# Feed-forward and key/value products on the unnormalised residual, the token's factor applied at the evacuation

### Which function is being tuned?

```python
# h: residual after the convolution module, (tokens, 1024)
xn = rmsnorm(h, norm_ffn[0])
h = h + swiglu(xn, ffn_w_gate[0], ffn_w_up[0], ffn_w_down[0])   # silu(xn @ gate) * (xn @ up) @ down, 2816 wide
kv = rmsnorm(h, norm_kv) @ w_kv                                  # 1024 -> 6 slots x 4 heads x 64
# rmsnorm(h, g) = h * g / sqrt(mean(h * h over channels) + eps)
```

### What does the change do?

Feed-forward: VectorE multiplies each chunk of the residual by the norm weight alone, right after the residual is made, and the gate and up products run on that. The squares (now on ScalarE), their sums, the last block projection and the transposes for the convolution's rows are put between the four chains of the first unit. VectorE multiplies the gate and up products by the token's factor as it takes them out of PSUM; silu then runs in SBUF. ScalarE issues its list of transfers after the first silu, not before the norm. Key/value product: VectorE adds the residual chunk by chunk, ScalarE multiplies each chunk by the norm weight, the first group of products runs on these, and sums and bias tables follow that group. Three small matmuls turn the token's factor into a column, with which ScalarE scales at the evacuation.

```diff
 # ScalarE
             act.wait_ge(sem("pw2_mm"), 4)
-            for dst, name in [(ohs, "oh_smp"), ...
...
-            norm(1)
             hidden_act(NB - 1)
-            tails_out(0)
-            tails_out(1)
-            blocks_out(NB - 1)
-            tails_out(2)
+            act.wait_ge(sem("norm_out"), 2 * KD)
+            for c in (slice(0, KD // 2), slice(KD // 2, KD)):
+                sc.activation(xnT[:, c, :], hT[:, c, :], ACT.Square).then_inc(sem("norm_sq"), 1)
+            blocks_out(NB - 1)
+            norm(1, 6)
+            for j in range(3):
                 act.wait_ge(sem("convo_mm"), j + 1)
...
             for u in range(11):
-                act.wait_ge(slot_used, START["ffn"] + 2 * u + 2)
-                if u >= 2:
-                    act.wait_ge(sem("ffn_ev"), u - 1)
-                bk = 4 * (u % 2)
-                sc.activation(e0[:, u % 2], ps[:, bk:bk + 2, 0:T], ACT.Silu).then_inc(sem("gate_act"), 1)
+                act.wait_ge(sem("pw1_scaled"), 8 + 2 * u + 1)
+                sc.activation(e0[:, u % 2], e0[:, u % 2], ACT.Silu).then_inc(sem("gate_act"), 1)
+                if u == 0:
+                    for dst, name in [(ohs, "oh_smp"), ...
...
-            norm(2)
+            for c in range(KD):
+                act.wait_ge(sem("h_ready"), c + 1)
+                sc.activation(xnT[:, c, :], hT[:, c, :], ACT.Copy, scale=vec[:, KVN + c:KVN + c + 1]).then_inc(sem("norm_out"), 1)
+            for c in (slice(0, KD // 2), slice(KD // 2, KD)):
+                sc.activation(acc[:, c, :], hT[:, c, :], ACT.Square).then_inc(sem("norm_sq"), 1)
+            norm(2, 7)
...
+            act.wait_ge(sem("rk_mm"), 1)
+            sc.activation(rk[:, 0:2], ps[:, 7, 420:422], ACT.Copy)
+            link(sc.activation(rk[0:TSN, 2:3], ps[0:TSN, 7, 422:423], ACT.Copy))
             for j in range(6):
...
-                sc.activation(kv[:, 0:2, j * KVC:(j + 1) * KVC], ps[:, bk:bk + 2, 0:KVC], ACT.Copy)
+                for t in range(2):
+                    sc.activation(kv[:, t, own], ps[:, bk + t, 0:KVC], ACT.Copy, scale=rk[:, t:t + 1])
                 for r in range(4):
...
-                ins.then_inc(sem("kv_ev"), 1)
+                link(ins)
+                sc.activation(kv[0:TSN, 2, own], kv[0:TSN, 2, own], ACT.Copy, scale=rk[0:TSN, 2:3]).then_inc(sem("kv_ev"), 1)
 # VectorE
                 link(ins)
-            norm(1, acc)
+                for c in (2 * j, 2 * j + 1):
+                    v.tensor_scalar(acc[:, c, :], hT[:, c, :], vec[:, FFN0 + c:FFN0 + c + 1], None, ALU.mult)\
+                     .then_inc(sem("norm_out"), 1)
+            dve.wait_ge(sem("norm_root"), 2)
+            link(v.reciprocal(rstd, rstd))
             for u in range(11):
+                e, bk, own = e0[:, u % 2], 4 * (u % 2), Hf[:, 2 * u:2 * u + 2, :]
+                dve.wait_ge(slot_used, START["ffn"] + 2 * u + 2)
+                v.tensor_tensor(e, ps[:, bk:bk + 2, 0:T], pair, ALU.mult).then_inc(sem("pw1_scaled"), 1)
+                v.tensor_tensor(own, ps[:, bk + 2:bk + 4, 0:T], pair, ALU.mult).then_inc(sem("pw1_scaled"), 1)
+                dve.wait_ge(sem("pw1_scaled"), 8 + 2 * u + 2)
                 dve.wait_ge(sem("gate_act"), 4 + u + 1)
-                v.tensor_tensor(Hf[:, 2 * u:2 * u + 2, :], e, ps[:, bk + 2:bk + 4, 0:T], ALU.mult)\
-                 .then_inc(sem("ffn_ev"), 1)
-            dve.wait_ge(slot_used, START["down"] + 11)
-            link(v.tensor_tensor(hT, hT, ps[:, :, 0:T], ALU.add))
+                v.tensor_tensor(own, own, e, ALU.mult).then_inc(sem("ffn_ev"), 1)
...
-            norm(2, acc)
+            dve.wait_ge(slot_used, START["down"] + 11)
+            for c in range(KD):
+                v.tensor_tensor(hT[:, c, :], hT[:, c, :], ps[:, c, 0:T], ALU.add).then_inc(sem("h_ready"), 1)
+            dve.wait_ge(sem("norm_root"), 3)
+            v.reciprocal(rstd, rstd).then_inc(sem("rstd_ready"), 1)
 # TensorE
-            norm(1, acc)
+            pe.wait_ge(sem("norm_out"), KD + 6)
             turned(NB - 1)
+            fresh.append(("norm_out", KD))
...
+            for u in range(11):
+                if u == 1:
+                    pe.wait_ge(sem("convout_ready"), 3)
+                elif u:
+                    pe.wait_ge(sem("pw1_scaled"), 8 + 2 * (u - 1))
+                bk = 4 * (u % 2)
+                for j in range(2):
+                    w = cols_view(slot(START["ffn"] + 2 * u + j))
+                    for c in range(2):
+                        ins = linear(w, c, ps[:, bk + 2 * j + c, 0:T], acc)
+                        if c:
+                            ins.then_inc(slot_used, 1)
+                        if u == 0 and j == 0 and c == 0:
+                            project(NB - 1)
+                            norm_sums(1, xnT, 6)
+                        elif u == 0 and j == 0:
+                            pe.wait_ge(sem("co_ev"), NB)
+                            for k in range(KD):
+                                ins = tr(ps[0:30, 4 + k // 4, (k % 4) * P:(k % 4 + 1) * P], fullP[:, k, TP:TP + 30], ident)
+                            ins.then_inc(sem("convo_mm"), 1)
+                        elif u == 0 and c == 0:
+                            pe.wait_ge(sem("norm_root"), 2)
+                            pe.wait_ge(sem("tail_ready"), 1)
+                            tails(0)
+                            pe.wait_ge(sem("convout_ready"), 1)
+                            tails(1)
             pe.wait_ge(sem("ffn_ev"), 11)
...
-            norm_sums(2, acc)
...
             fresh.append(("norm_out", 2 * KD))
             for j in range(6):
-                if j == 1:
-                    pe.wait_ge(sem("prepared"), BIASES)
...
-                for t, (t0, n) in enumerate(TILES[:2]):
-                    for k in range(KD):
-                        operand(k)
-                        mm(ps[0:n, bk + t, 0:KVC], xnT[:, k, t0:t0 + n], w[:, k, :],
-                           start=(k == 0), stop=(k == KD - 1))
+                for k in range(KD):
+                    operand(k)
+                    if j == 0 and k == 0:
+                        pe.wait_ge(sem("h_ready"), 2)
+                    for t, (t0, n) in enumerate(TILES[:2]):
+                        mm(ps[0:n, bk + t, 0:KVC], xnT[:, k, t0:t0 + n], w[:, k, :], start=(k == 0), stop=(k == KD - 1))
+                    if j == 1 and k == 4:
+                        pe.wait_ge(sem("rstd_ready"), 1)
+                        for t, (t0, n) in enumerate(TILES):
+                            ins = mm(ps[0:n, 7, 420 + t:421 + t], rstd[:, t0:t0 + n], ident[:, 0:1], start=True, stop=True)
+                        ins.then_inc(sem("rk_mm"), 1)
...
+                if j == 0:
+                    norm_sums(2, acc, 7)
...
+            pe.wait_ge(sem("prepared"), BIASES)
             pe.wait_ge(sem("kv_ev"), 6)
```

More of the change, by code:

```diff
@@ L190, in build @@
         e0 = KT
+        rk = small[:, 2:5]
         phase()
@@ L817, in _ @@
             act.wait_ge(sem("pw2_mm"), 4)
[L818 to L829, removed]
@@ L830, in _ @@
-            act.dma_start(wr, a["moe_w_router"][0].rearrange("(k p) n -> p k n", p=P)).then_inc(sem("in_att"), 16)
-            norm(1)
-            hidden_act(NB - 1)
-            def tails_out(j):
+            hidden_act(NB - 1)
+            act.wait_ge(sem("norm_out"), 2 * KD)
[4 more added lines that the diff above has]
+            for j in range(3):
@@ L835, in tails_out @@
                 act.wait_ge(sem("convo_mm"), j + 1)
-                n, bk = (30 if j == 0 else 120), (2, 6, 2)[j]
+                n, bk = (30 if j == 0 else 120), (4, 6, 4)[j]
                 sc.activation(convo[0:n, j, :], ps[0:n, bk:bk + 2, :].rearrange("p a b -> p (a b)"), ACT.Copy)\
                   .then_inc(sem("convout_ready"), 1)
-            tails_out(0)
-            tails_out(1)
-            blocks_out(NB - 1)
-            tails_out(2)
             for u in range(11):
-                act.wait_ge(slot_used, START["ffn"] + 2 * u + 2)
-                if u >= 2:
-                    act.wait_ge(sem("ffn_ev"), u - 1)
-                bk = 4 * (u % 2)
-                sc.activation(e0[:, u % 2], ps[:, bk:bk + 2, 0:T], ACT.Silu).then_inc(sem("gate_act"), 1)
+                act.wait_ge(sem("pw1_scaled"), 8 + 2 * u + 1)
@@ new lines, in _ @@
+                sc.activation(e0[:, u % 2], e0[:, u % 2], ACT.Silu).then_inc(sem("gate_act"), 1)
+                if u == 0:
+                    for dst, name in [(ohs, "oh_smp"), (lastb, "last_bucket"), (ownt, "own_token"), (maskw, "mask_win"),
+                                      (rowh, "row_head"), (rowhalf, "row_half"), (samekv, "same_kv"), (flip, "flip"),
+                                      (ohtoe, "oh_toe"), (rel33[0:NBK, :], "rel_bias"),
+                                      (before, "before"), (earl8, "earlier8"), (erow, "expert_row"), (ranked.rearrange("p a b -> p (a b)"), "places"), (edge, "rank_edge")]:
+                        act.dma_start(dst, a[name]).then_inc(sem("in_att"), 16)
```

(63 more changed lines are left out.)

### Where does the old version spend its time?

The page is one execution under the profiler, slowest core; times in us unless marked ns, Lnnn a source line. Parts: engine busy times, 40 slices in busy tenths (PEclk is TensorE's granted clock), DMA queues, the critical chain, the costliest instruction groups (busy, mean ns, idle before and its releaser), DMA issues.

```text
span 1795.5 us, 43071 instructions
## 1 busy us (share of the span) xinstructions
PE 1648.5 (92%) x19124; PEld 1208.8 (67%) x19124; DVE 385.3 (21%) x842; ACT 278.9 (16%) x610; POOL 137.9 (8%) x198
## 2 busy tenths in 40 slices
PE   7989999799999899998987799889997999999982
PEld 5789997577777778666666455479554569845541
DVE  2999011200000301665514000000000000001002
ACT  2310001100000011555412110100010100001011
POOL 0272000300000001122200000000000000000001
PEclk9999999899999999999998899999998999999997
DMA  9666656594475461669865599998999998889995
GB/s 262 169 191 190 190 190 213 181 359 131 139 300 180 133 154 66 271 218 295 281 160 214 210 367 390 393 382 291 382 353 400 384 396 318 338 307 357 394 390 196
DMA packets 275149, 481.76 MB, mean 268 GB/s; under 512 B 33072, under 2 KB 149690, under 8 KB 274584
## 3 DMA queue, kind: packets, MB, share of 16 engines
q1 hardware_dynamic: 245216, 396.72, 64.0%
q0 software_dynamic: 13120, 45.15, 7.3%
q10 hardware_dynamic: 16632, 37.15, 5.5%
HBM read 446.33 MB, written 40.98 MB: 271 GB/s over the span
## 4 chain that ended last, share of the span: by engine, by line
PE 49%; issue 44%; ACT 3%; DVE 2%; ACTq 1%; DMA 1%; POOL 0%; POOLq 0%; DVEq 0%
PE ps L1565 17%; PE ps L1624 9%; PE ps L1719 5%; PE ps L1741 2%; PE ps L1906 2%; PE ps L1764 2%; PE ps L1825 1%; PE ps L1917 1%; PE ps L1973 1%; PE ps L1821 1%; PE ps L1534 1%; ACT arena L967 1%; PE ps L1856 1%; PE ps L1838 1%; ACT arena L976 1%
## 5 line engine op out<-in xcount | busy, mean ns | idle before, releaser
L1565 PE MATMUL ps<-arena 128*128 128x288 f32 x1216 | 304.1, 414 | 1.8 <-ACT arena L837 1.1
L1565 PEld LDWEIGHTS ps<-arena 128*128 128x128 f32 x1216 | 235.2, 194 | 68.4 <-ACT arena L837 1.5
L2119 PE MATMUL ps<-arena 128*32 128x256 f32 x4224 | 249.4, 388 | 21.1 <-DMA arena<-in_moe_w_up 20.0
L2119 PEld LDWEIGHTS ps<-arena 128*32 128x32 f32 x4224 | 136.4, 111 | 114.6 <-issue 31.8
L2066 PE MATMUL ps<-arena 128*128 128x128 f32 x1408 | 159.2, 276 | 6.4 <-DMA arena<-in_moe_w_gate 6.4
L1624 PE MATMUL ps<-arena 64*64 64x128 f32 x4096 | 160.1, 311 | 5.1 <-issue 5.0
L2066 PEld LDWEIGHTS ps<-arena 128*128 128x128 f32 x1408 | 158.8, 193 | 7.3 <-issue 7.3
L1624 PEld LDWEIGHTS ps<-arena 64*64 64x64 f32 x4096 | 155.4, 249 | 9.5 <-issue 8.8
L2153 PE MATMUL ps<-arena 128*32 128x256 f32 x2640 | 149.1, 380 | 12.7 <-DMA arena<-in_moe_w_down 12.7
L1482 DVE TENSOR_TENSOR arena<-arena,ps 64x256 f32<-64x256 f32 (+2 forms) x66 | 32.5, 492 | 501.7 <-ACT arena L1040 501.7
L2153 PEld LDWEIGHTS ps<-arena 128*32 128x32 f32 x2640 | 82.7, 109 | 74.7 <-DMA arena<-in_moe_w_down 19.0
(11 more groups left out here) (348 smaller groups left out, 1359.1 us busy)
## 6 DMA issues: line engine op xcount, KB each, us to landing
arena<-in_moe_w_gate SPq DMA_DIRECT2D x88, 1024.0 KB, 13.8
arena<-in_moe_w_up SPq DMA_DIRECT2D x88, 1024.0 KB, 12.5
arena<-in_moe_w_down SPq DMA_DIRECT2D x88, 1024.0 KB, 12.2
arena<-in_cache_kv SPq DMA_DIRECT2D x176, 256.0 KB, 5.7
arena<-in_cache_kv POOLq DMA_DIRECT2D x80, 256.0 KB, 7.3
xg_scratch<-arena POOLq DMA_DIRECT2D x26, 512.0 KB, 17.6
arena<-in_conv_w_pw SPq DMA_DIRECT2D x12, 1024.0 KB, 13.1
arena<-in_ffn_w_gate SPq DMA_DIRECT2D x11, 1024.0 KB, 11.9
```

Source lines behind the costliest of these rows:

```text
L1565: ins = mm(dst, w[:, k, c * P:(c + 1) * P], rhs[:, k, :], start=(k == 0), stop=(k == KD - 1))
L2119: ins = mm(ps[quarter(j), bk, 0:2 * P], XeT[:, k, quarter(g)], pair[m][k], start=(k == 0), stop=(k == KD - 1), skip_group_check=True)
```

### How long did it take before?

| | before |
|---|---|
| median of 3 runs | 1800.13 us (1797.56 to 1800.36) |
| profiled execution, its own time | 1797.2 us |
| profiled execution, span | 1795.5 us |
| TensorE (PE) matmul busy | 1648.5 us (92%) |
| VectorE (DVE) busy | 385.3 us (21%) |
| ScalarE (ACT) busy | 278.9 us (16%) |
| GpSimd (POOL) busy | 137.9 us (8%) |
| mean DMA rate | 268 GB/s |

### Faster or slower?

Run time went down by 1.1%.

The change made the kernel faster: median 1778.8 us (1777.18 to 1785.26, 4 runs) against 1799.54 us (1797.56 to 1800.36, 4 runs). The ratio is 0.9893, with a 95% interval of 0.9866 to 0.992, which is 14 to 24 us of 1799.5. The ratios and intervals given here are taken over all runs of a comparison, so they differ a little from the quotient of the two medians.

What follows compares the result with a forecast made beforehand. The prediction took TensorE to bound the kernel where the change acts, losing time at the two norms. Its terms, -13.9 - 6.1 + 1.4 = -18.6 us, gave 1781.5 us, range 1777 to 1788.

Steps and rivals of the forecast that it cites:

- the start of the feed-forward: Ahead of the feed-forward and in its first unit: nearly all of 14.4 us lost should go, giving -13.9 us.
- the key/value product with its end: Second norm and key/value product: -6.1 us at the front, +0.7 us for the longer evacuation at the end.
- the three waits: TensorE idle ahead of the feed-forward: 2.50 us before the squares' sum, 7.56 before the last projection, 1.11 before the first product.
- the first unit's slow start: First feed-forward unit: 18.7 us against 15.5 for the next, so 3.2 us more lost, expected nearly all to go.
- new handovers: At the feed-forward's start: 0.5 us left as a new cost against the 14.4 us of losses.
- VectorE's extra passes: In the eleven feed-forward units: they hide behind 15.5 us of products in the other banks.
- The ends: End of the feed-forward and key/value products: evacuation one pass longer, 0.7 us twice, +1.4 us.
- the later stages only start earlier: Stages after the changed products: they start earlier and are otherwise unchanged, with no term in the sum.
- The case for slower: Feed-forward units: unhidden scaling, activation and product hold TensorE, 11 x 2.2 = 24 us, about 1806 us; chance of slower 0.03.

### Why was the prediction right?

It forecast 1781.5 us in a range of 1777 to 1788 and measured 1778.8 us. The direction, the place and the mechanism were right; that the sum came so close is partly luck. It had -13.9 us for the start of the feed-forward, +0.7 us for its end, and -5.4 us for the key/value product with its end, -18.6 us in all. The traces show -16.3, +1.4 and -2.1, which is -17.0 us: errors of opposite sign. The medians differ by 20.7 us, with 14 to 24 us as the interval. The two profiled spans differ by 19.8 us, of which 3.0 us arose ahead of the change, in a stage whose end lies between 310.4 and 318.6 us over seven profiles.

**Main cause.** TensorE bounded the kernel at both norms, and it lost time there in two ways: standing still, and running at a lower clock afterwards. Take the front, the stretch from the end of the convolution module's last product to the end of the feed-forward's first unit. There TensorE idled 2.50 + 7.56 + 1.11 = 11.2 us, and the work that takes 24.5 us at the upper clock took 5.1 us more, 40.8 us in all. With products on the raw residual there is always a chain to run while the squares, root and reciprocal are made; both losses are gone, and the stretch takes 24.5 us. These 16.3 us are nearly all of the 17.0 us that the traces show. With the key/value half put back and the feed-forward half kept, the stretch again took 24.5 us and the kernel 1785.3 us against 1798.2. Within the feed-forward half, the moved list was tried by itself; the squares' move to ScalarE and the new order of the small work were not.

**The front was undersized.** The prediction took the three waits and 3.2 us for the first unit's slow start (18.7 us against 15.5), and kept 0.5 us back for new handovers: 13.9 us. The step that failed is that it counted slow work only in the unit. The small work between the waits was slow as well: the block projection went from 2.83 us to 1.85, and the turning of eight blocks of rows from 1.96 us to half of the 1.91 us that sixteen take now. The stretches, before (projection, turning) and after (projection); columns: stretch and length, busy time of PE, weight load, DVE, ACT and POOL, granted clock, DMA share, GB/s:

```profile
329.58:332.41 2.83, 2.83 (x16) 1.90 (x17) 2.80 (x7) 1.74 (x2) 0.00 (x0) 0.50 0.00 0
332.41:334.37 1.96, 1.96 (x9) 1.56 (x8) 0.73 (x2) 0.48 (x2) 0.00 (x0) 0.50 0.00 0
```

```profile
314.51:316.36 1.85, 1.85 (x18) 1.32 (x17) 0.00 (x0) 0.00 (x0) 0.00 (x0) 1.00 0.00 0
```

Those 2.0 us and the 0.5 us kept back make up about the 2.4 us that were missing.

**That the slow first unit is the clock, caused by the idle time,** the prediction did not say; it counted a "slow start" and assumed that it would go with the waits. A run showed it: with fourteen products whose result nobody reads put into the old kernel's longest wait, and nothing else, the unit took 15.8 us instead of 18.7, and its granted clock was 1.00 instead of 0.84; the projection and the turning behind that wait took 1.85 and 1.09 us. The Trainium skill, "TensorE: Matmul & The Clock Gate", Part 1, says that the throttled clock is the default state and that activity releases it; this case's traces agree, with 0.75 in a stretch of the old kernel where TensorE was busy for half the time and 1.00 in the changed kernel's front, where it was busy throughout. In its section "Loop structure matters more than you think" the same page of the Trainium skill says: "Whether your matmuls stay warm is determined by **your loop nest**". The change is an instance of it: nearly the same work in another order.

**The algebra and the moved list need each other.** The prediction named ScalarE's list of 26 transfers only in passing, as what stands ahead of the root. Moved by itself behind the last silu, the list gave 6 us (1793.2 us against 1799.6). Put back ahead in the changed kernel, it made TensorE wait 8.97 us and gave back most of the gain (1793.9 us against 1798.2 for the old kernel). And moved in the old kernel to the place where the change has it, it made the kernel slower, 1803.8 us against 1798.2, because the second unit's silu then came 37 us after the first and TensorE waited 7.27 us for a PSUM bank that came free only behind that silu. In the changed kernel VectorE empties PSUM and the silu reads SBUF, so a delay of 30 us between the same two silus costs nothing. The prediction counted VectorE's extra passes only as a cost; they also buy this freedom.

**The key/value product was oversized.** Forecast -6.1 us at its front and +0.7 at its end, -5.4; measured -3.7 up to the turning of the keys, and -2.1 with the query product behind it. The wait fell from 4.35 to 1.16 us as estimated, and the three small matmuls that turn the factor took 0.66 us, as estimated. What failed is the silent assumption that the clock would hold here. In the trace of the changed kernel it does not (columns as above):

```profile
587.00:595.10 8.10, 8.10 (x101) 6.20 (x101) 2.35 (x2) 0.50 (x1) 0.00 (x0) 0.97 0.39 129
595.10:604.30 9.20, 9.20 (x39) 7.73 (x39) 4.25 (x14) 2.78 (x10) 0.00 (x0) 0.84 0.65 199
```

TensorE is busy all the time, but the 3 us in front are the bias tables, 2.3 us of them matmuls of 16 or 1 columns, and the second group then runs at 0.84. From the start of that group to the next, with the sample's rows, it takes 605.38 - 595.15 = 10.2 us; a steady group takes 8.1 us in the kernel before (627.91 - 619.77), so 2.1 us are lost and not 0.7. In another profile with the same key/value code, that of the changed kernel with the list put back ahead, the group took 8.8 us at a clock of 1.00, which is the 0.7 us of the forecast. So the loss in the second group belongs to one execution; that the thin matmuls cause it was not tested.

**The ends: the waits were right, what follows them was not.** 0.7 us at each end was forecast. The wait in front of the down product rose from 1.53 to 2.43 us, the one in front of the keys' turning from 1.50 to 2.37. The units and their end cost 1.4 us together; the half microsecond beyond that wait is the pace of the units, 15.57 us each against 15.52. The prediction also had the later stages only start earlier. But behind the keys' longer wait the query product, whose code is the same, took 32.93 us instead of 31.31 (first before, then changed, with the stretch where the clock was low):

```profile
664.19 31.31 PE L1764 MATMUL ps<-arena 128*128 128x288 f32 x128
```

```profile
642.52 32.93 PE L1809 MATMUL ps<-arena 128*128 128x288 f32 x128
642.60:646.00 3.40, 3.40 (x8) 2.49 (x9) 0.00 (x0) 1.19 (x2) 0.00 (x0) 0.52 0.94 345
```

It took 31.31 us in all five profiles taken with the old key/value code, behind a wait of 1.50 us, and 32.93 and 32.87 us in the two with the new code, behind 2.37 us; in the second of these the turning itself was slow as well, 3.48 against 2.24 us. That the wait is the cause was not tested by itself.

**The case for slower did not come.** It was that three passes per unit would hold TensorE. The second unit took 15.5 us as before, and TensorE waited nowhere inside the units: the banks alternate, and VectorE empties one set in 1.4 us.

### What carries over to other kernels?

Where a factor per token stands between a product and its operand, let the product run on the raw operand and apply the factor at the evacuation: the wait for the statistics then runs under the products. Price such a wait by its idle time and by the slower work that follows it; here 11.2 us of idle brought 5.1 us more. A wait that grows elsewhere is priced the same way: 0.9 us more in front of the keys went with 1.6 us more behind them. Before a queue of transfers is moved, look for what waits for the next instruction behind it in its engine's stream, and for which buffers that instruction frees.

### What did the runs show of the hardware?

Issuing transfers is work on the issuing engine, and its price went with the traffic. The same 26 transfers from ScalarE took 12.3 us (0.45 us for most of them) in the old kernel, while DMA moved 110 GB/s, and 13.3 us behind the last silu at 213 GB/s. They took 30.0 us in the changed kernel at 371 GB/s, and 36.7 us behind the old kernel's first silu (0.8 to 1.7 us for most, one of them 9.28 us), while zero fill and weights moved 398 GB/s. Traffic was not varied by itself.

A TensorE that the profile shows as busy can still lose clock: in the changed kernel 8.1 us without a gap were followed by a granted 0.84. The same work kept 1.00 in the profile with the list put back ahead, so it does not always happen. In the old kernel's front the clock was still 0.84 in 18.7 us in which TensorE was busy without a gap, so the loss outlasts the idle time that brought it; with that idle time filled by extra products the next unit ran at 1.00.

Equal waits do not always cost the same. Behind 2.43 us in front of the down product the clock stayed at 1.00 in two profiles of the changed code and was 0.95 over 31.4 us in the third.
